# A layer with conv, pooling and experts: LayerNorm's root as a power on GpSimd, and no barrier ahead of the convolution

**Profiler page.** One profiled execution on the slowest core, in us unless ns is written; L12 is line 12 of the kernel. 1 busy time (PEld: TensorE's weight loads), 2 busy tenths in 40 slices (PEclk: granted clock), 3 DMA queues, 4 the chain that ended last, 5 costly groups with the idle time before them and its releaser, 6 DMA issues.

```text
span 2625.1 us, 28456 instructions; the slowest of 8 cores (2596.0 to 2625.1 us)
## 1 busy us (share of the span) xinstructions
PE 1909.4 (73%) x9236; PEld 872.0 (33%) x9236; DVE 1040.2 (40%) x1505; ACT 716.0 (27%) x1060; POOL 670.4 (26%) x644
## 2 busy tenths in 40 slices
PE   3667768777557596587762129998889898886886
PEld 1333323333223242243330014444434344332332
DVE  1355434333325635443336652221212121125887
ACT  1210223333322002333430022221212121115775
POOL 3101000000111100000003005463545455344665
PEclk9788988888768798798885569999999899898999
DMA  9907201652394270044227108999999999984453
GB/s 184 149 11 100 29 0 41 113 105 80 110 156 88 44 85 0 32 81 93 73 84 226 61 17 249 266 273 266 283 263 274 275 272 271 283 177 146 163 163 111
DMA packets 144289, 373.93 MB, mean 142 GB/s; under 512 B 14992, under 2 KB 50704, under 8 KB 144144
## 3 DMA queue, kind: packets, MB, share of 16 engines
q1 hardware_dynamic: 88896, 268.97, 32.0%
q0 software_dynamic: 55248, 103.14, 25.6%
HBM read 348.57 MB, written 107.22 MB: 174 GB/s over the span
## 4 chain that ended last, share of the span: by engine, by line
PE 40%; DMA 18%; DVE 16%; issue 10%; ACT 7%; SPq 5%; POOL 3%; DVEq 1%; POOLq 0%; ACTq 0%
PE ps L492 12%; DMA stage<-w_exp_gate 8%; PE ps L542 7%; SPq L304 3%; PE ps L694 3%; PE ps L723 3%; DMA stage<-w_exp_down 3%; PE ps L672 3%; DMA WA<-w_in 3%; PE ps L677 3%; DMA stage<-w_exp_up 3%; PE ps L598 2%; PE ps L581 2%; SPq L311 1%; POOL we L352 1%
## 5 line engine op out<-in xcount | busy, mean ns | idle before, releaser
L492 PE MATMUL ps<-hT,WA 128*128 128x512 bf16 x1792 | 453.9, 416 | 82.5 <-ACTq L254 56.3
L352 POOL CAST we<-stage 128x2048 bf16<-128x2048 f32 x132 | 256.7, 1948 | 207.1 <-DMA stage<-w_exp_gate 102.0
L362 POOL TENSOR_SCALAR st<-st 128x1 f32<-128x1 f32 x64 | 13.4, 210 | 1154.9 <-ACT h2t L807 936.5
L542 PE MATMUL ps<-vpad,dg 128*128 128x512 bf16 x992 | 223.7, 388 | 101.2 <-DVE dg L1020 101.2
L492 PEld LDWEIGHTS ps<-hT,WA 128*128 128x128 bf16 x1792 | 186.4, 105 | 332.5 <-issue 160.9
L672 PE MATMUL ps<-xgT,we 128*128 128x512 bf16 x1024 | 243.6, 381 | 1.4 <-DVE xgT L1227 1.0
L677 PE MATMUL ps<-xgT,we 128*128 128x512 bf16 x1024 | 242.3, 379 | 0.0
L694 PE MATMUL ps<-we,hidT 128*128 128x512 bf16 x1024 | 238.2, 390 | 4.0 <-DVE hidT L1236 4.0
L1236 DVE TENSOR_TENSOR hidT<-ps,sge 128x512 bf16<-128x512 f32 x128 | 88.5, 691 | 356.6 <-PE ps L677 351.0
L864 ACT ACTIVATE sge<-ps 128x512 f32<-128x512 f32 x128 | 76.5, 597 | 361.4 <-PE ps L672 349.9
L542 PEld LDWEIGHTS ps<-vpad,dg 128*128 128x128 bf16 x992 | 98.0, 99 | 227.3 <-issue 115.3
(11 more groups left out here) (191 smaller groups left out, 2413.6 us busy)
## 6 DMA issues: line engine op xcount, KB each, us to landing
stage<-w_exp_gate SPq DMA_DIRECT2D x44, 1024.0 KB
stage<-w_exp_up SPq DMA_DIRECT2D x44, 1024.0 KB
stage<-w_exp_down SPq DMA_DIRECT2D x44, 1024.0 KB
we<-w SPq DMA_DIRECT2D x15, 2048.0 KB, 38.8
xtA<-x SPq DMA_DIRECT2D x40, 512.0 KB, 10.8
acc_scr<-x1t SPq DMA_DIRECT2D x32, 512.0 KB, 2.7
x<-acc_scr SPq DMA_DIRECT2D x32, 512.0 KB, 4.4
out<-ot SPq DMA_DIRECT2D x32, 512.0 KB, 4.8
```

The lines of the kernel that those rows point to most:

```text
L352: e.tensor_copy(out=WE[ex % 2][c // 4][:, 2 * (c % 4):2 * (c % 4) + 2, :], in_=stage[ch % NST][:]).then_inc(sem["wc"], 1)
L492: r = e.matmul(psf(bank), lhsT=W[:, k, c0:c0 + 128], rhs=hT[:, k, b * 512:(b + 1) * 512], start=(k == 0), stop=(k == 7))
L542: r = e.matmul(psf(G % 4), lhsT=dg[i % 2][:, k, :], rhs=vpad[:, i, b * 512 + k: b * 512 + k + 512], start=(k == 0), stop=(k == 30))
```

**Old kernel.**

| | before |
|---|---|
| time, median of 3 runs | 2624.49 us (2623.09 to 2668.1) |
| the profiled execution: time, span | 2626.63 us, 2625.1 us |
| busy: PE, DVE, ACT, POOL | 73%, 40%, 27%, 26% |
| chain that ended last: PE, DMA, DVE, issue, ACT, POOL | 40%, 18%, 16%, 10%, 7%, 3% |
| mean granted TensorE clock, 8 cores | 0.868 to 0.876 |

**Task.**

```python
h = rms_norm(x, norm1_g)
z = einsum("bsd,dk->bsk", h, w_in)          # glu_a | glu_b | pool_in | gate_conv | gate_pool
v = glu_a * sigmoid(glu_b)
v = depthwise_conv(v, conv_w, width=31, centred) + conv_b
v = silu(layer_norm(v))                     # (v - mu) * rsqrt(var + EPS) * g + b, over 512 channels
y_conv = einsum("bsc,cd->bsd", v, w_conv_out)
y_pool = multiscale_pool(pool_in, w_pool, pool_scale)     # windows 2, 4, 8, 16
merged = sigmoid(gate_conv + bc) * y_conv + sigmoid(gate_pool + bp) * y_pool
x = x + einsum("bsd,de->bse", merged, w_out)
# router: softmax of rms_norm(x) @ w_router, the 256 best tokens per expert and sequence
x = x + expert_choice_ffn(rms_norm(x), ...)  # 16 experts, SwiGLU
x = x + sigmoid(rms_norm(x) @ w_pg + b_pg) * rms_norm(p @ w_ple)
return rms_norm(x, final_g)
```

**Change tried.**

- The LayerNorm's `1/sqrt(var + EPS)` becomes one `pow` with exponent -0.5 on GpSimd, 128x512, instead of Sqrt (ScalarE) and reciprocal (VectorE).
- The barrier between the first stage and the convolution goes; each engine waits for what it needs. The diagonals `dg` lie over the buffers of the x tiles and of the normalized tiles, and the first two are built ahead of the last two `pool_block` calls.
- Within a pair of blocks the even block's groups come first (`ORDER`), so that its statistics come after seven of eight groups; its LayerNorm stands before the last group's evacuation.
- In the third stage `router` is split in transposes and product, with the next gates between them; the search loop has two of its four small steps beside the count; the first expert's 12 casts go from GpSimd to ScalarE; in the final stage the next tile's transposes stand between the two halves of the gate product; the loads of three weight matrices are issued after four tiles.

```diff
+    ORDER = ((0, 0), (0, 1), (1, 0), (1, 1), (2, 0), (3, 0), (2, 1), (3, 1))
+    DG_FREE = (2, 4, 7, 8)
@@ GpSimd
-            barrier(e, 3 * s + 1)
+            e.wait_ge(sem["pu"], 16 * (s + 1))
...
+            for B in range(4 * s, 4 * s + 4):
+                e.wait_ge(sem["var"], 2 * B + 2)
+                if B >= 1:
+                    e.wait_ge(sem["tt"], 8 * B)
+                e.tensor_tensor(out=rstdt[:], in0=vart[:], in1=mhalf[:, 0:1].broadcast_to([128, 512]), op=ALU.pow).then_inc(sem["rstdt"], 1)
...
-        for c in range(12):
-            cast(0, c)
@@ TensorE
-            barrier(e, 3 * s + 1)
+            e.wait_ge(sem["v"], 16 * (s + 1))
+            e.wait_ge(sem["sg"], 16 * (s + 1))
+            e.wait_ge(sem["ua"], 8 * (s + 1))
+            e.wait_ge(sem["ud"], 8 * (s + 1))
...
             for p in range(2):
-                for i in range(4):
+                for pos, (i, bb) in enumerate(ORDER):
...
+                    if pos == 6:
+                        statistics(2 * p)
+                    if p == 1 and pos == 1:
                         statistics(1)
-            statistics(2)
             statistics(3)
...
-                            router(n - 1)
+                            router_transposes(n - 1)
+                    m = 4 * (b - 1) + j // 2
+                    if m >= 2 and j % 2 == 0:
+                        router_product(16 * s + m - 2)
...
-                r = e.matmul(psf(2 + 2 * s2 + h), lhsT=ones_row[0:1, :], rhs=bple_row[0:1, h * 512:(h + 1) * 512], start=False, stop=True)
-            r.then_inc(sem["gm"], 1)
-            if i + 1 < 32:
-                final_transposes(i + 1)
+                e.matmul(psf(2 + 2 * s2 + h), lhsT=ones_row[0:1, :], rhs=bple_row[0:1, h * 512:(h + 1) * 512], start=False, stop=True).then_inc(sem["gm"], 1)
+                if h == 0 and i + 1 < 32:
+                    final_transposes(i + 1)
@@ ScalarE
-                    e.activation(out=rstdt[:], in_=vart[:], func=AF.Sqrt).then_inc(sem["lrt"], 1)
@@ VectorE
+                if b == 3:
+                    e.wait_ge(sem["tr"], 16 * (s + 1))
+                    e.wait_ge(sem["sw"], 16 * 3)
+                    build_dg(8 * s)
+                    build_dg(8 * s + 1)
                 if b >= 1:
                     pool_block(b - 1)
             pool_block(3)
-            barrier(e, 3 * s + 1)
...
-                e.wait_ge(sem["lrt"], B + 1)
-                e.reciprocal(out=rstdt[:], in_=rstdt[:]).then_inc(sem["rstdt"], 1)
                 e.wait_ge(sem["rstdt"], B + 1)
...
+            for p in range(2):
+                q = 8 * s + 4 * p
+                evacuate(p, 0)
+                evacuate(p, 1)
+                build_dg(q + 2)
+                evacuate(p, 2)
+                evacuate(p, 3)
+                build_dg(q + 3)
+                evacuate(p, 4)
+                evacuate(p, 5)
+                evacuate(p, 6)
+                if p == 0:
+                    build_dg(q + 4)
+                layer_norm(2 * p)
+                evacuate(p, 7)
+                if p == 0:
+                    build_dg(q + 5)
+                layer_norm(2 * p + 1)
...
-            rstep(e.tensor_scalar(out=tmp1[:], in0=cnt[:], scalar1=CAP - 0.5, scalar2=0.5 if bit < 23 else 1.0, op0=ALU.is_ge, op1=ALU.subtract))
-            rstep(e.tensor_tensor(out=tmp2[:], in0=tmp1[:], in1=half[:], op=ALU.mult))
-            rstep(e.tensor_tensor(out=cand[:], in0=cand[:], in1=tmp2[:], op=ALU.add))
-            rstep(e.tensor_scalar(out=half[:], in0=half[:], scalar1=0.5, scalar2=None, op0=ALU.mult))
+            rstep(e.scalar_tensor_tensor(out=tmp1[:], in0=cnt[:], scalar=CAP - 0.5, in1=half[bit % 2][:], op0=ALU.is_ge, op1=ALU.mult))
+            rstep(e.tensor_tensor(out=cand[:], in0=tmp2[:], in1=tmp1[:], op=ALU.add))
```

More of the change, by code:

```diff
@@ L54 @@
            "rm", "rn", "rs", "one", "hin", "hix", "dg1", "tix", "idx",
-           "trg", "xTa", "xTd", "wc", "eg", "eu", "sge", "hid", "dn", "ya", "yd",
+           "trg", "xTa", "xTd", "wc", "w0", "eg", "eu", "sge", "hid", "dn", "ya", "yd",
            "g3", "fc", "fq", "fr", "h3", "pbf", "trf", "tcp", "gm", "em", "sig", "gtp", "eq", "em1", "er", "t2", "x3", "oq", "or", "ot"]
@@ L159, in build @@
     c_act = sb.take("c_act", [128, 4, S], BF16)
-    dg = [sb.take("dg%d" % i, [128, 31, 128], BF16) for i in range(2)]
     conv_blk = [sb.take("conv_blk%d" % i, [128, 4, 512], F32) for i in range(2)]
+    sd = Bump(nc, base, 143 * K + 4 * UW * 4, 206 * K)
+    dg = [sd.take("dg%d" % i, [128, 31, 128], BF16) for i in range(2)]
+    sb = Bump(nc, base, 143 * K + 4 * UW * 4 + 2 * 31 * 256, 206 * K)
     sq = sb.take("sq", [128, 2, 512], F32)
@@ L220, in build @@
     ones_bf = rm.take("ones_bf", [128, 128], BF16)
-    base2, cand, half, cnt, tmp1, tmp2, need = [rm.take(n, [128, 32], F32)
-                                                for n in ("base2", "cand", "half", "cnt", "tmp1", "tmp2", "need")]
+    base2, cand, half0, half1, cnt, tmp1, tmp2, need = [rm.take(n, [128, 32], F32)
+                                                        for n in ("base2", "cand", "half0", "half1", "cnt", "tmp1", "tmp2", "need")]
+    half = (half0, half1)
     fw = Bump(nc, base, 8 * K, 56 * K)
@@ L273, in sp_program @@
                 e.dma_start(out=XT[n % NXT][:], in_=x[n * 128:(n + 1) * 128, :]).then_inc(sem["xld%d" % (n % NXT)], 16)
-            barrier(e, 3 * s + 1)
-            barrier(e, 3 * s + 2)
+            barrier(e, 2 * s + 1)
             for n in range(16 * s, 16 * s + 3):
@@ L291, in sp_program @@
                 e.wait_ge(sem["h2s%d" % k], 16 * 8 * (s + 1))
-            barrier(e, 3 * s + 3)
+            barrier(e, 2 * s + 2)
         e.dma_start(out=rtab[:], in_=rtab_d).then_inc(sem["rtb"], 16)
@@ L308, in sp_program @@
                 ch = 12 * ndirect(ex) + c12
-                if ch >= NST:
-                    e.wait_ge(sem["wc"], ch - NST + 1)
+                if ch >= 12 + NST:
+                    e.wait_ge(sem["wc"], ch - NST - 11)
+                elif ch >= NST:
+                    e.wait_ge(sem["w0"], ch - NST + 1)
                 e.dma_start(out=stage[ch % NST][:], in_=W32[m][ex, c * 256:(c + 1) * 256, :].rearrange("(k p) f -> p k f", p=128)).then_inc(sem["wl%d" % (ch % NST)], 16)
@@ L320, in sp_program @@
             load_f(i)
-        barrier(e, 7)
+        barrier(e, 5)
         for i in range(NFE, NF):
@@ L371, in convert @@
                             max_dma_last_dim=2048).then_inc(sem["wcv"], 16)
[L373 to L378, removed]
         for s in range(NSEQ):
@@ L386, in pool_program @@
                 mixing_root(4 * (n % 8), "ssq", "sroot", "rstd", n)
+                if n == 3:
+                    for k in range(4):
+                        e.dma_start(out=Wco[:, k, :], in_=w_co[k * 128:(k + 1) * 128, :]).then_inc(sem["wrest"], 16)
+                    for g in range(4):
+                        e.dma_start(out=Wpool[:, g, :], in_=w_pool[g, :, :]).then_inc(sem["wrest"], 16)
+                    for k in range(8):
+                        e.dma_start(out=Wout[:, k, :], in_=w_out[k * 128:(k + 1) * 128, :]).then_inc(sem["wrest"], 16)
                 if n % 16 in (4, 7, 10):
                     convert(8 * s + (n % 16 - 4) // 3)
-            barrier(e, 3 * s + 1)
+            e.wait_ge(sem["pu"], 16 * (s + 1))
             for k in range(8):
@@ L516, in pe_program @@
                         transposes_a(B + 1, jp)
-            barrier(e, 3 * s + 1)
+            e.wait_ge(sem["v"], 16 * (s + 1))
+            e.wait_ge(sem["sg"], 16 * (s + 1))
+            e.wait_ge(sem["ua"], 8 * (s + 1))
+            e.wait_ge(sem["ud"], 8 * (s + 1))
             def statistics(b):
                 B = 4 * s + b
-                e.wait_ge(sem["cb"], 8 * (B // 2 + 1))
+                e.wait_ge(sem["cb"], 8 * (B // 2) + (6 if b % 2 == 0 else 8))
                 if B >= 2:
@@ L532, in pe_program, with router_transposes @@
             for p in range(2):
-                for i in range(4):
+                for pos, (i, bb) in enumerate(ORDER):
+                    G = 16 * s + 8 * p + pos
+                    b = 2 * p + bb
                     e.wait_ge(sem["dg"], 8 * s + 4 * p + i + 1)
[L535 to L545, removed]
+                    if G >= 4:
+                        e.wait_ge(sem["cb"], G - 3)
+                    r = None
+                    for k in range(31):
+                        r = e.matmul(psf(G % 4), lhsT=dg[i % 2][:, k, :], rhs=vpad[:, i, b * 512 + k: b * 512 + k + 512], start=(k == 0), stop=(k == 30))
+                    r.then_inc(sem["cv"], 1)
+                    if pos == 6:
+                        statistics(2 * p)
+                    if p == 1 and pos == 1:
                         statistics(1)
-            statistics(2)
             statistics(3)
-            barrier(e, 3 * s + 2)
+            barrier(e, 2 * s + 1)
             e.wait_ge(sem["wa"], 16 * (16 + 16 * s))
             e.wait_ge(sem["wrest"], 16 * 16)
```

(93 more changed lines are left out.)

**Outcome.** The kernel now needs 15.3% more time.

The changed kernel takes 3024.04 us (3022.12 to 3036.49, 4 runs) where the kernel before takes 2624.39 us: a ratio of 1.1535, with a 95% interval of 1.1495 to 1.1574. It is 15% slower. In some executions the cores of one die have a lower granted clock than the others and take some per cent longer; ratios and intervals leave these out, and of the kernel with a product in place of the power, where it happened each time, only the four cores of the faster die are compared.

A forecast was written before the change was run, and what follows sets the result against it. The prediction took TensorE's own order, with its waits at the seams, to bound the changed stages. Gains of 40 (convolution and LayerNorms) + 140 (router) + 8 (search) + 20 (final stage) = 208 us gave 2416 us, range 2360 to 2485.

The forecast's parts named there:

- The size of the power: LayerNorm root on GpSimd: a 128x512 power taken as nine steps of a 1.4 us product, 12 us, the least certain number.
- the strongest way to the other side: Power on GpSimd without overlap between elements: 189 us for 512 columns, six in the path, about 3480 us; slower given 0.10.
- How many powers are in the path: LayerNorms ahead of and around the convolution: the power's duration counts three times per sequence, six in all.
- The forecast's own sum for a sequence: First stage and convolution: 56 us less per sequence by laying out the new order, less three times the power's duration.
- The seam and the new order of blocks: First stage and convolution: TensorE's waits at pooling and LayerNorms shrink; 2 x (56 - 36) = 40 us gained in both sequences.
- The wait for the third diagonal: Ahead of the convolution: TensorE waits some 9 us for VectorE to build it after pooling, net 17 us of 26 gained.
- The split router: Third stage: TensorE's wait for h2T shrinks; 24 of 32 tiles fall from 20.4 to about 14.5 us, some 140 us.
- The search: Search loop: two small steps drop out in each of 23 rounds, about 8 us gained.
- The final stage: Final stage: up to 44.6 us of wait for pT goes, but VectorE is near its limit, so 20 us gained.
- The experts stay bound by the weight stream: Experts' stage: stays bound by the weight stream; no gain counted in the sum.

**Why the prediction was right or wrong.**

The forecast was 2416 us; the kernel took 3024 us, on the other side. The main cause is one instruction: the power of 128x512 on GpSimd takes 81.9 us, and all eight of them hold the core up. With Sqrt and reciprocal put back alone, the kernel took 2419.7 us against 2612.3 us for the kernel before in the same comparison.

- **The size of the power: the step that failed.** It was guessed as nine times a product of 1.4 us, 12 us in all. It is 81.9 us, 79 times the 1.04 us that a product takes on the same operands in the same place. The Trainium skill, "GPSIMD Engine Reference", section 3.1, has about 2.6 cycles per element for a two-input operation, and its section 1 a clock of 1.2 GHz; the estimate from them, 512 x 2.6 / 1.2 = 1109 ns, is near the product's 1038 ns. With the power halved to 256 columns it took 41.1 us: 159 ns a column.
- **The evidence was in the trace, and it was read as a far corner.** A power on 128x1 took 0.56 us in the kernel before, a two-operation instruction on 128x1 ahead of it 0.19 us:

```profile
528.88 0.19 POOL L362 TENSOR_SCALAR st<-st 128x1 f32<-128x1 f32 x1 [17.99 <-ACT h2t L807]
```

The difference, 0.37 us for one column, was named as the strongest way to the other side, with 189 us for 512 columns and a kernel of about 3480 us. In truth some 0.3 to 0.4 us of the 0.56 are fixed and 0.16 us are the column (by the slope between 256 and 512 columns), which makes 82 us for 512. Nothing in the trace put the power at 12 us rather than at 80, and with all eight in the path the kernel gets slower from about 5.4 + 193 / 8 = 30 us on (an estimate; 193 us is what the rest gains); a chance of 0.10 for slower was much too small.
- **How many powers are in the path.** Laid out with a short power, three of four per sequence showed. At 82 us the fourth shows too: the odd block's statistics wait for an evacuation that VectorE does only after the even block's LayerNorm. TensorE waited there four times, 313.0 us; with the short root only twice, 18.1 us. With the power on half of the columns, 40.2 us less of VectorE's wait for each, the kernel was 314 to 326 us faster, which is eight halves and not six. The forecast's own sum for a sequence (56 us gained, less the powers), taken with four powers of 82 us, is 56 - 4 x 82 = -272 us and meets the measured loss of 272 us in the first sequence (357.6 to 629.6 us); that it does so to the microsecond is chance, since the 56 us were some 8 too large, as the next point shows.
- **The seam and the new order of blocks: right in kind, a little large.** For a root of 5.4 us the layout gives 2 x (56 - 3 x 5.4) = 80 us. With the root put back, the first stage and the convolution took 325.6 and 312.4 us in place of 357.6 and 343.4: 63 us. The wait for the third diagonal, said as 9 us, was 6.8 us in the first sequence.
- **The split router: right, mis-sized.** Said: 140 us, 24 tiles of the 32 at 14.5 in place of 20.4 us. Measured: 13.9 us a tile, but 118 to 119 us in the two third stages, because only ten tile periods of each sequence got shorter, not twelve: in the first sequence the eleven groups of transposes from 467.4 to 667.5 us before lay 200 us apart from first to last, and 139 us (743.5 to 882.6) after. The wait for h2T fell from 134.0 to 43.0 us; 17.8 of the 21.5 us left in the first sequence stand before its last six router products, where there are no gates left to put between.
- **The search: too small by 17 us.** Said 8 us for two small steps in 23 rounds. From the first to the last of its 32 products it went from 116.8 to 91.7 us. The two steps took 0.29 us each with the gap behind them, 23 x 0.58 = 13 us; the other 12 us go with the first expert's casts, which went to ScalarE: before, eleven VectorE steps that met a cast on GpSimd took 11.9 us more in sum than their like (see the last section). That share is read from the traces and was not run by itself.
- **The final stage: missed.** Said 20 us gained, measured 6 us lost (250.4 to 256.8). TensorE still waits for pT, 41.8 us in place of 44.6, and most tiles still take 7.3 us. Four times TensorE now also waits 1.4 to 1.7 us for the next tile's h, the normalized tile from ScalarE (before, only once, ahead of the first tile), and those tiles take 9.0 to 9.3 us, which is about the loss; why h is late there was not followed up. The loop that sets it runs through the other engines:

```profile
2901.91 1.89 PE L752 MATMUL ps<-Wpg,h3T 128*128 128x512 bf16 x8 [1.85 <-DVE pT L1300]
...
2906.98 1.02 ACT L929 ACTIVATE gt<-ps 128x1024 f32<-128x1024 f32 x1 [2.54 <-PE ps L753]
...
2908.14 2.35 POOL L481 TENSOR_TENSOR gt<-gt,pgb 128x1024 f32<-128x1024 f32 x1 [3.01 <-ACT gt L929]
...
2911.68 1.28 DVE L1321 SCALAR_TENSOR_TENSOR t<-ps,st,gt 128x1024 f32<-128x1024 f32 x1 [1.04 <-POOL st L485]
...
2915.47 0.68 DVE L1298 COPY h3T<-ps 128x1024 bf16<-128x1024 bf16 x1
```

The gate product (2901.91), the sigmoid (2906.98), GpSimd's product (2908.14), then VectorE's product (2911.68) and two more long steps, and only then h3T (2915.47), which is for the gate product two tiles later. Transposes that are ready earlier wait for the same VectorE step; the sigmoid waits for both halves of the gate product, which the transposes now stand between. That this loop sets the pace is read from the timeline and was not tested by a run.
- **The experts stay bound by the weight stream: right.** 793.6 us before, 791.2 after, at 264 GB/s and a DMA share of 0.97 to 0.99.

Without the power the gain is 193 us (2612.3 to 2419.7), where the terms of the forecast, with a root of 5.4 us, would have given 80 + 140 + 8 + 20 = 248 us. That 2419.7 us lies near the forecast 2416 is no merit of it: a root too dear by 7 us, six times, took off 40 of the 55 us by which the gains were too large, and the kernel before was 12 us faster in that comparison.

**What to carry to other kernels.**

Price an operation from a row of the same function at two sizes; where only one column has been seen, give the per-column cost its full weight, and take a single run of that instruction before it is put between two engines. An operation may leave a busy engine for an idle one and lose if it stands in a chain of waits: 5.5 to 10.4 us on ScalarE and VectorE here became 82 us on GpSimd, and each was exposed because the other engines' programs were in order behind it. And when parts of a change are bundled, run each alone: the other parts together gained 193 us here, and one lost some 600.

**What the runs showed of the hardware.**

- GpSimd's power costs by the column: 0.56 us for 128x1, 41.12 us for 128x256, 81.92 us for 128x512, within 0.05 us in all 8 instances and in both orders of the kernel. The product on the same tile costs 1.04 us.
- VectorE's steps on SBUF took longer when they met a cast of f32 to bf16 on GpSimd. In the search of the kernel before (timeline):

```profile
1430.93 0.69 DVE L1161 TENSOR_TENSOR mask<-affs,cand 128x512 bf16<-128x512 f32 x1
...
1435.21 1.89 POOL L352 CAST we<-stage 128x2048 bf16<-128x2048 f32 x1 [0.89 <-DMA stage<-w_exp_down]
1435.34 2.31 DVE L1161 TENSOR_TENSOR mask<-affs,cand 128x512 bf16<-128x512 f32 x1
...
1438.55 1.89 POOL L352 CAST we<-stage 128x2048 bf16<-128x2048 f32 x1 [1.44 <-DMA stage<-w_exp_down]
1439.28 1.20 DVE L1164 TENSOR_SCALAR tmp<-cnt 128x32 f32<-128x32 f32 x1
1440.58 0.19 DVE L1165 TENSOR_TENSOR tmp<-tmp,half 128x32 f32<-128x32 f32 x1
...
1441.44 1.89 POOL L352 CAST we<-stage 128x2048 bf16<-128x2048 f32 x1 [1.01 <-DMA stage<-w_exp_down]
1441.46 2.42 DVE L1161 TENSOR_TENSOR mask<-affs,cand 128x512 bf16<-128x512 f32 x1
...
1444.57 1.89 POOL L352 CAST we<-stage 128x2048 bf16<-128x2048 f32 x1 [1.23 <-DMA stage<-w_exp_down]
1444.71 0.69 DVE L1141 TENSOR_REDUCE cnt<-ps 128x32 f32<-128x512 f32 x1 [0.83 <-PE ps L618]
```

The mask takes 0.69 us alone (1430.93) but 2.31 and 2.42 us when it begins with a cast (1435.34, 1441.46): it ends about 0.6 us after the cast does. A step on 128x32 takes 1.20 us beside a cast (1439.28); the same step has a median of 0.18 us over the 23 rounds. The reduction, which reads PSUM, takes its usual 0.69 us beside one (1444.71). In the whole search eleven steps are longer in this way, by 11.9 us in sum. After the change ScalarE does these casts, in 1.91 us each, and all 23 masks take 0.69 us. The Trainium skill, "GPSIMD Engine Reference", section 1, says that GpSimd's ways into SBUF are shared with VectorE, with contention for VectorE instructions that have two SBUF inputs or run in a two-port mode; the mask has two such inputs, and the trace agrees. The step on 128x32 has one, and no run here shows whether it ran in such a mode. The price is then not GpSimd's time but VectorE's, in a loop that VectorE bounds.
- The power itself slowed nothing in this way: VectorE did nothing while it ran, 658.4 us of waiting for 655.4 us of powers.
